# State-space gating and norm moved into the first inverse, exponents on ScalarE, base products ahead of the second chunk, and reordered feed-forward copies

## The edit

It moves operations between engines and within their queues.

- The 16 exponents of the state-space decays (subtract, then min with 0) leave VectorE. ScalarE takes them as Relu of the negated difference and an Exp with scale -1, in front of each group.
- VectorE makes the rate-scaled products (`BT`, `KT`, `RT`) one by one between steps of the state-space part, and no longer all ahead of it; `AT` goes behind the raw copy of part 3.
- Gating of the state-space output goes into the first level of the first inverse, its squares and norm sums behind it, the rates and the normed output behind levels 1 and 2. Some banks change for it.
- The base products of the second chunk are issued at the end of the first chunk. VectorE takes one of the two copies of the output `Y`; a split of memory weights (`mem_low(5)`) moves into the second inverse.
- In the feed-forward, the copies of the hidden tensor to f16 go behind the weight split of the next block.

```diff
--- before
+++ after
@@ -1203,32 +1203,21 @@
                     *mark("ssd_vector", "ssd x token-major", c))
-                if c == 0:
-                    dve.wait_ge(*at("ssd cumulative"))
-                    nc.vector.tensor_copy(cstok.rearrange("p c h -> p (c h)"), banks[4][:, 32:48]).then_inc(
-                        *mark("ssd_vector", "ssd cumulative column"))
+            dve_rwkv_bt(dve)
+            dve.wait_ge(*at("ssd cumulative"))
+            nc.vector.tensor_copy(cstok.rearrange("p c h -> p (c h)"), banks[4][:, 32:48]).then_inc(
+                *mark("ssd_vector", "ssd cumulative column"))
             dve_z(dve, 0)
             dve.wait_ge(*at("ssd bc"))
-            nc.vector.tensor_tensor(GT, quarters(5), over(const("incl"), 4), ALU.mult).then_inc(*mark("ssd_vector"))
-
-            def exponents(c, g):
-                b = (1, 2, 3, 7)[2 * c + g]
-                for i in range(4):
-                    hd = 4 * g + i
-                    nc.vector.tensor_scalar(EX[g][:, i, :], quarters(b)[:, i, :], cstok[:, c, hd:hd + 1], 0.0,
-                                            ALU.subtract, ALU.min).then_inc(
-                        *mark("ssd_vector", "ssd exponent", c, g, i))
-
+            nc.vector.tensor_tensor(GT, quarters(5), over(const("incl"), 4), ALU.mult).then_inc(
+                *mark("ssd_vector", "ssd gt"))
             for g in range(2):
                 dve.wait_ge(*at("ssd sums", 0, g))
-                dve.wait_ge(*so_far("ssd_vector"))
+                dve.wait_ge(*at("ssd cumulative column"))
                 nc.vector.tensor_tensor(dect[:, 4 * g:4 * g + 4], quarters(1 + g)[:, :, C - 1],
...
                     *mark("ssd_vector", "ssd decay exponent", g))
-                if g == 0:
-                    dve.wait_ge(*at("ssd silu", 5))
-                exponents(0, g)
-            dve_mem_low16(dve, (0,))
+            dve_rwkv_kt(dve)
             dve.wait_ge(*at("ssd decay"))
...
@@ -1238,15 +1227,11 @@
                 dve.wait_ge(*at("ssd decays", 0, g))
+                dve.wait_ge(*at("ssd gt"))
                 nc.vector.tensor_tensor(MT[g], EX[g], over(GT[:, 2 * g, :], 4), ALU.mult).then_inc(
                     *mark("ssd_vector", "ssd mt", 0, g))
-            for g in range(2):
-                if g:
-                    dve_mem_low16(dve, (1,))
-                dve.wait_ge(*at("ssd sums", 1, g))
-                dve.wait_ge(*at("ssd cexp", g))
-                dve.wait_ge(*at("ssd mt", 0, g))
-                exponents(1, g)
+            dve_rwkv_rt(dve)
+            dve_mem_low16(dve, (0, 1, 2))
             dve.wait_ge(*at("ssd state"))
...
@@ -1254,22 +1239,23 @@
                     *mark("ssd_vector", "ssd mt", 1, g))
+            dve_mem_low16(dve, (3, 4))
             mem_low(dve, 0)
-            dve_mem_low16(dve, (2, 3, 4))
             dve_z(dve, 1)
             dve_mem_low16(dve, (5, 6, 7))
-            dve.wait_ge(*at("proj1 out", 12))
-            for g in range(2):
-                dve.wait_ge(*at("ssd y", 1, g))
-                for j in range(2):
-                    i = 2 * g + j
-                    nc.vector.scalar_tensor_tensor(YS[:, i, :], XS(i), par("ssd_d", i), halves(5 + g)[:, j, :],
-                                                   ALU.mult, ALU.add).then_inc(*mark("ssd_vector"))
-                dve.wait_ge(*so_far("ssd_vector"))
-                dve.wait_ge(*at("z silu", g))
-                nc.vector.tensor_tensor(YS[:, 2 * g:2 * g + 2, :], YS[:, 2 * g:2 * g + 2, :],
-                                        zs[:, 2 * g:2 * g + 2, :], ALU.mult).then_inc(
-                    *mark("ssd_vector", "ssd gated", g))
+
+        def dve_ssd_gate(dve, g):
+
+            dve.wait_ge(*at("ssd y", 1, g))
+            for j in range(2):
+                i = 2 * g + j
+                nc.vector.scalar_tensor_tensor(YS[:, i, :], XS(i), par("ssd_d", i), halves(5 + g)[:, j, :],
+                                               ALU.mult, ALU.add).then_inc(*mark("ssd_vector"))
+            dve.wait_ge(*so_far("ssd_vector"))
+            dve.wait_ge(*at("z silu", g))
+            nc.vector.tensor_tensor(YS[:, 2 * g:2 * g + 2, :], YS[:, 2 * g:2 * g + 2, :],
+                                    zs[:, 2 * g:2 * g + 2, :], ALU.mult).then_inc(
+                *mark("ssd_vector", "ssd gated", g))
 
...
@@ -1278,32 +1264,49 @@
             for i in range(4):
-                nc.vector.scalar_tensor_tensor(mix[:, i, :], YS[:, i, :], par("ssd_norm", i), halves(5)[:, i // 2, :],
+                nc.vector.scalar_tensor_tensor(mix[:, i, :], YS[:, i, :], par("ssd_norm", i), halves(6)[:, i // 2, :],
                                                ALU.mult, ALU.mult).then_inc(*mark("ssd_vector", "mix1", i))
 
+        def act_ssd_exponents(act, c, g):
+
+            act.wait_ge(*at("ssd sums", c, g))
+            act.wait_ge(*at("ssd cumulative column"))
+            for i in range(4):
+                hd = 4 * g + i
+                nc.scalar.activation(EX[g][:, i, :], quarters((1, 2, 3, 7)[2 * c + g])[:, i, :], ACT.Relu,
+                                     bias=cstok[:, c, hd:hd + 1], scale=-1.0).then_inc(
+                    *mark("ssd_act", "ssd exponent", c, g, i))
+            act.wait_ge(*at("ssd exponent", c, g, 3))
+            nc.scalar.activation(EX[g], EX[g], ACT.Exp, scale=-1.0).then_inc(*mark("ssd_act", "ssd decays", c, g))
+
         def act_ssd(act):
+            act.wait_ge(*at("ssd silu", 7))
             for g in range(2):
                 act.wait_ge(*at("ssd decay exponent", g))
-            nc.scalar.activation(dect, dect, ACT.Exp).then_inc(*mark("ssd_act", "ssd decay"))
-            for g in range(2):
-                act.wait_ge(*at("ssd exponent", 0, g, 3))
-                nc.scalar.activation(EX[g], EX[g], ACT.Exp).then_inc(*mark("ssd_act", "ssd decays", 0, g))
+                act_ssd_exponents(act, 0, g)
+                if g == 0:
+                    act.wait_ge(*at("ssd decay exponent", 1))
+                    nc.scalar.activation(dect, dect, ACT.Exp).then_inc(*mark("ssd_act", "ssd decay"))
             for g in range(2):
...
             for g in range(2):
-                act.wait_ge(*at("ssd exponent", 1, g, 3))
-                nc.scalar.activation(EX[g], EX[g], ACT.Exp).then_inc(*mark("ssd_act", "ssd decays", 1, g))
+                act.wait_ge(*at("ssd mt", 0, g))
+                act_ssd_exponents(act, 1, g)
             act_rwkv_turn(act)
...
             nc.scalar.preload_act_table_set("sqrt_and_others")
+
+        def act_ssd_squares(act):
             for g in range(2):
...
                     *mark("ssd_act", "ssd squares", g))
+
+        def act_ssd_root(act):
             act.wait_ge(*at("ssd group total"))
-            nc.scalar.activation(group_rate, banks[2][:, 0:4], ACT.Sqrt, bias=eps[:, 4:5],
+            nc.scalar.activation(group_rate, banks[6][:, 0:4], ACT.Sqrt, bias=eps[:, 4:5],
                                  scale=1.0 / 256 / W_SCALE ** 2).then_inc(*mark("ssd_act", "ssd group root"))
...
@@ -1316,19 +1319,17 @@
                 pe.wait_ge(*at("ssd squares", g))
-                pe.wait_ge(*at("ssd exponent", 0, 1, 3))
                 for c in range(NC_):
                     for j in range(2):
-                        mm = nc.tensor.matmul(banks[2][:, 2 * g + c:2 * g + c + 1],
+                        mm = nc.tensor.matmul(banks[6][:, 2 * g + c:2 * g + c + 1],
                                               xbc[:, 2 * g + j, c * C:(c + 1) * C], ones[:, 0:1],
...
             pe.wait_ge(*at("ssd group rates"))
-            pe.wait_ge(*at("k token-major"))
             for n in range(4):
-                mm = nc.tensor.transpose(quarters(5)[:, n, :], group_rate[:, n:n + 1].broadcast_to([P, P]), ident)
+                mm = nc.tensor.transpose(quarters(6)[:, n, :], group_rate[:, n:n + 1].broadcast_to([P, P]), ident)
             mm.then_inc(*mark("ssd_pe", "ssd rates bank"))
...
@@ -1627,22 +1628,34 @@
 
-        def dve_rwkv_scaled(dve):
+        def dve_kk_unit(dve):
 
...
                                         ALU.mult).then_inc(*mark("rwkv_vector", *(("kk unit",) if i else ())))
-            dve.wait_ge(*so_far("rwkv_vector"))
+
+        def dve_rwkv_at(dve):
+            dve.wait_ge(*at("kk unit"))
             dve.wait_ge(*at("E1"))
...
                 *mark("rwkv_vector", "AT"))
+
+        def dve_rwkv_bt(dve):
+            dve.wait_ge(*at("kk unit"))
             dve.wait_ge(*at("E2"))
...
             nc.vector.tensor_tensor(flat(BT), flat(BT), flat(KK), ALU.mult).then_inc(*mark("rwkv_vector", "BT"))
+
+        def dve_rwkv_kt(dve):
+            dve.wait_ge(*at("rate scaled"))
+            dve.wait_ge(*at("k prime"))
             nc.vector.tensor_tensor(flat(E2), flat(E2), flat(KP), ALU.mult).then_inc(*mark("rwkv_vector", "KT"))
+
+        def dve_rwkv_rt(dve):
+            dve.wait_ge(*at("E1"))
```

(89 more changed lines are left out.)

## The program it belongs to

```python
# SSD: y of each chunk, from decays exp(cs_i - cs_j) on the causal part
decay_in = jnp.exp(_segsum(a))
scores = jnp.einsum("bclhn,bcshn->bhcls", Ch, Bh)
y_diag = jnp.einsum("bhcls,bcshp->bclhp", scores * decay_in, X)
...
y = _ssd_chunked(xh, dt, A, Bm, Cm) + d_skip.astype(jnp.float32)[:, None] * xh
y = y.reshape(b, T, SSD_D) * jax.nn.silu(z)                     # gating
y = y.reshape(b, T, SSD_GROUPS, SSD_D // SSD_GROUPS)
y = y * lax.rsqrt(jnp.mean(y * y, axis=-1, keepdims=True) + NORM_EPS)
return y.reshape(b, T, SSD_D) * norm_g.astype(jnp.float32)
...
# RWKV-7, one step a token
def step(S, inp):
    r_t, w_t, k_t, v_t, a_t, b_t = inp
    sa = jnp.einsum("bhij,bhj->bhi", S, a_t)
    S = S * w_t[:, :, None, :] + sa[..., None] * b_t[:, :, None, :] + v_t[..., None] * k_t[:, :, None, :]
    return S, jnp.einsum("bhij,bhj->bhi", S, r_t)
...
# feed-forward
u = _causal_dwconv(hn @ ffn_w_up[l], ffn_conv_w[l], ffn_conv_b[l])
gate, val = jnp.split(u, 2, axis=-1)
f = (jax.nn.silu(gate) * val) @ ffn_w_down[l]
```

## Baseline

| | |
|---|---|
| median time | 769.1 us |
| profiled execution, time | 765.5 us |
| profiled execution, span | 763.7 us |
| PE busy | 741.5 us, 97% |
| VectorE (DVE) busy | 559.7 us, 73% |
| ScalarE (ACT) busy | 423.1 us, 55% |
| GpSimd (POOL) busy | 61.7 us, 8% |
| line 1218 on DVE: exponents, 128x128 each, x16 | 4.5 us, mean 343 ns |

### One profiled run, no edit

One profiled execution on the slowest core, in us unless ns is written; L12 is line 12 of the kernel. 1 busy time (PEld: TensorE's weight loads), 2 busy tenths in 40 slices (PEclk: granted clock), 3 DMA queues, 4 the chain that ended last, 5 costly groups with the idle time before them and its releaser, 6 DMA issues.

```text
span 763.7 us, 16837 instructions
## 1 busy us (share of the span) xinstructions
PE 741.5 (97%) x7250; PEld 603.2 (79%) x7250; DVE 559.7 (73%) x906; ACT 423.1 (55%) x673; POOL 61.7 (8%) x104
## 2 busy tenths in 40 slices
PE   9999889889999999999999999999999999999997
PEld 7888777779868888888886777788878888865554
DVE  4799977663978999998666986899766576663443
ACT  6699452222664666667555763297554566653442
POOL 0000123030021011101002000002002000000000
PEclk9999989999999999999999999999999999999999
DMA  9990252111393456545791563338336065555101
GB/s 320 397 369 22 90 213 99 40 61 56 118 323 111 154 180 219 220 169 201 244 389 46 191 247 116 111 112 329 113 111 221 1 221 222 221 220 180 70 1 55
DMA packets 67145, 129.47 MB, mean 170 GB/s; under 512 B 3968, under 2 KB 28032, under 8 KB 66816
## 3 DMA queue, kind: packets, MB, share of 16 engines
q1 hardware_dynamic: 66032, 126.07, 45.4%
q0 software_dynamic: 320, 1.64, 0.6%
q10 hardware_dynamic: 720, 0.70, 0.3%
HBM read 127.35 MB, written 1.05 MB: 168 GB/s over the span
## 4 chain that ended last, share of the span: by engine, by line
PE 65%; DVE 20%; ACT 9%; DMA 3%; issue 2%; SPq 0%; DVEq 0%
PE bank L590 19%; PE bank L706 14%; PE bank L2971 11%; DVE arena L541 8%; DVE arena L2274 3%; PE bank L2361 3%; PE bank L1437 3%; DMA ring<-in_w_in_dram 3%; PE bank L809 2%; PE bank L700 2%; ACT arena L532 2%; PE bank L1456 1%; PE bank L2842 1%; PE bank L2823 1%; PE bank L1694 1%
## 5 line engine op out<-in xcount | busy, mean ns | idle before, releaser
L541 DVE SCALAR_TENSOR_TENSOR arena<-ring,arena 128x1024 f16<-128x1024 f32 x194 | 228.3, 1221 | 71.1 <-ACT arena L532 70.8
L590 PE MATMUL bank<-hg,arena 128*128 128x256 f16 x2496 | 276.1, 273 | 0.9 <-DVE arena L541 0.9
L590 PEld LDWEIGHTS bank<-hg,arena 128*128 128x128 f16 x2496 | 243.0, 98 | 33.3 <-issue 3.1
L532 ACT ACTIVATE arena<-ring 128x1024 f16<-128x1024 f32 x194 | 191.9, 1043 | 88.1 <-PE bank L2971 37.6
L2971 PE MATMUL bank<-arena 128*128 128x512 f16 (+1 forms) x480 | 83.6, 336 | 0.0
L2971 PEld LDWEIGHTS bank<-arena 128*128 128x128 f16 x480 | 47.0, 98 | 36.1
L706 PE MATMUL bank<-arena 128*128 128x256 f16 x528 | 58.2, 273 | 0.2 <-DVE arena L541 0.2
L706 PEld LDWEIGHTS bank<-arena 128*128 128x128 f16 x528 | 51.5, 98 | 6.8 <-issue 0.9
L706 PE MATMUL bank<-mix,arena 128*128 128x256 f16 x480 | 52.9, 273 | 0.0
L706 PEld LDWEIGHTS bank<-mix,arena 128*128 128x128 f16 x480 | 47.0, 98 | 5.7
L590 PE MATMUL bank<-xv,arena 128*128 128x256 f16 x336 | 37.4, 273 | 0.0
(11 more groups left out here) (404 smaller groups left out, 943.1 us busy)
## 6 DMA issues: line engine op xcount, KB each, us to landing
ring<-in_w_in_dram SPq DMA_DIRECT2D x12, 2048.0 KB, 9.9
ring<-in_ffn_w_up_dram SPq DMA_DIRECT2D x22, 1024.0 KB, 7.5
ring<-in_w_ff_dram SPq DMA_DIRECT2D x8, 2048.0 KB, 8.9
ring<-in_w_ff_dram SPq DMA_DIRECT2D x16, 1024.0 KB, 6.1
ring<-in_ffn_w_down_dram SPq DMA_DIRECT2D x11, 1024.0 KB, 6.1
ring<-in_w_out_dram SPq DMA_DIRECT2D x8, 1024.0 KB, 7.4
ring<-in_w_xk_dram SPq DMA_DIRECT2D x2, 2048.0 KB, 11.6
ring<-in_w_xv_dram SPq DMA_DIRECT2D x2, 2048.0 KB, 8.2
```

The costliest lines, as they stand in the source:

```text
L532: nc.scalar.activation(quarter(halves_of(chunk)[0], chunk, q), quarter(slot(*chunk), chunk, q), ACT.Copy, scale=W_SCALE).then_inc(*mark("w ...
L541: nc.vector.scalar_tensor_tensor(quarter(halves_of(chunk)[1], chunk, q), quarter(slot(*chunk), chunk, q), W_SCALE, quarter(halves_of(chunk ...
L590: mm = nc.tensor.matmul(out_, weight[a][:, k, cols], src[:, k, b, :], start=(first and i == 0), stop=(last and i == 2), skip_group_check=True)
```

## A guess before measuring

PE, busy 741.5 of 763.7 us, was taken as the bound, so only its waits and slow clock could yield. Gains of 5 and 2 us less 2 us of new waits gave 764 us from 769.1, range 758.5 to 769.5.

## On the chip

Run time stayed within half a per cent, up by 0.5%.

The kernel after the change takes 772.25 us in the median (768.24 to 774.11, 20 executions), against 767.4 us before (20 executions). The ratio is 1.005 with a 95% interval of 1.0034 to 1.0066: it is slower by half a per cent. The profiled execution of after took 772.46 us with a span of 770.6 us, 6.9 us more than before. PE is busy for 745.6 us (741.5 before), so 4.1 us of the 6.9 are PE being busy for longer with the same matmuls, and 2.8 us are idle time. The profiled execution of before (765.5 us) was a quick one, so the profiles differ by 2 us more than the medians.

What follows compares the result with a forecast made beforehand.

Steps and rivals of the forecast that it cites:

- 5 us of waits removed: State-space stage and inverses: waits on vector work, gated-output squares, second output copy, first X lose about 5 of 6.6 us.
- 2 us given back by the clock: Behind the waits at 110 and 154 us, matmuls at reduced clock speed up as holes shrink: 2 us back.
- third term: First inverse: two gatings of about 1.6 us each between steps with 1.5 to 2.5 us filler add about 2 us waits.
- The term of about 1 us for the chunk boundary: Chunk's output copied on two engines, with second chunk's base products meanwhile: about 1 us of a 1.5 us wait goes.
- Counting the feed-forward as zero: Feed-forward: three-product matmuls hardly wait, so the reordered copies there gain zero.
- The way to the other side: Inverse loses at each level what inserted work takes (3.2 us gating, 1.6 us end), more slow clock: 774 us; slower 0.08.

## Afterwards

### Why the prediction was wrong

I forecast 764 us from 769.1 by three terms: 5 us of waits removed, 2 us given back by the clock, 2 us of new waits in the first inverse. The kernel became slower instead, 772.25 us against 767.4, or 4.9 us. The main cause is the move of gating and norm into the first inverse, the stage of level after level in which bursts of 12 matmuls and some small jobs (the filler) keep PE busy between the steps. With that part undone the kernel took 766.45 us, within the noise of before; with that part alone it took 771.02 us against 767.45, a ratio of 1.0049 (1.003 to 1.0068). The step that failed is the third term: I put the new waits of the inverse at 2 us, and the inverse grew by 6.7, from 28.99 to 35.69 us. The other two terms brought much less than I had counted.

- That some 5 us of waits would go, first those of the state-space part and its norm, was right for their lines and wrong for the time. Three waits of 2.0, 1.8 and 1.5 us are gone; the one for the first X of the second inverse, which I had counted in part, is 1.2 us and was 1.3. PE ends the state-space part 2.65 us earlier, but its next products need VectorE's copy of the last gate tile. VectorE starts that at 101.76 us before and at 101.66 after: it lost 4.5 us of exponents, and was given four operations for the scaled products, which used to stand ahead of the state-space part and take 5.8 us in their new places (1.21, 1.22, 1.23 and 2.12), and a wait of 2.0 us for ScalarE, which now makes exponents before the decay. So PE's pause there grew from 0.5 to 3.1 us. I had priced what left VectorE's queue, and not followed the queue to the operation that PE waits for next.
- The term of 2 us for new waits in the inverse was mis-sized. I compared two gatings of 1.6 us with PE's filler, as if the inverse alone stood behind them. What waited was the filler: the bonus sum of level 1 needs four products on ScalarE, and they stood in its queue behind squares that wait for the second gating. That held PE for 2.8 to 3.3 us in each kernel that had the gating inside and the bonus behind it, read as 2.67 us of issue and 0.16 for ScalarE, as 1.73 and 1.57, as 1.60 and 1.69, or as 3.29 at one place. With the bonus products ahead of the squares that wait was gone.
- A second limit was hidden beside it: PE stops for 1.1 to 2.8 us at fixed places of its program, with nothing in the profile that it waits for. With only a load of 4 MB held back until level 2 the stop at 110 us was gone and the kernel took 773.52 us; with only the bonus products moved ahead it took 770.67 us; with both edits it took 768.48 us and the inverse fell from 35.69 to 30.31 us. The intervals of these times overlap, so it is the traces that show the two limits, and that a full set of DMA engines makes the stops was not shown: the second inverse has such stops, 1.40 us in before and 1.29 in after, with no load in flight.
- Two microseconds back from the clock was right for the second inverse and wrong in sign for the first. In the second, where I had read 0.63, the mean clock rose from 0.95 to 1.00 and PE's busy time fell by 1.2 us. In the first inverse the time at half clock rose from 7.0 to 20.7 us, and PE's busy time from 26.74 to 32.71 us; that is 6.0 of the 6.7 us that the inverse lost. 17.3 us of it followed the hole at 110 us. The norm sums alone, 16 matmuls, took 3.4 us there, and 3.0 before.
- The term of about 1 us for the chunk boundary was right: between the level-64 step and the second inverse PE gained 1.3 us, and that stretch is 18.5 to 18.9 us in the six kernels with this part of the change and 19.8 in the two without. At the end of the second chunk it lost 1.7 us again. VectorE's new copy of the output waits for the last product of the chunk, and the scaling of the last keys, for which the output projection waits, stood behind it. With the two exchanged the wait was zero and the kernel took 768.17 us, a ratio to before of 1.0008 (0.9987 to 1.0029), though its gating was still inside the inverse. So the loss is not fixed by the gating alone: that costs 3 to 4 us, which the rest of the change can about pay back once this wait is gone.
- Counting the feed-forward as zero was right: 561.5 and 561.7 us from the split half of the output projection on.
- The way to the other side that I named, 774 us by an inverse that loses at each level what is put into it, came near in its number and in the slow clock, and not in its mechanism: PE waited for its filler, behind ScalarE, and not for the steps of the inverse. I gave a slower kernel 8 chances in 100.

What stays open is how much of the slow clock belongs to each hole. The kernel with the keys exchanged has the same order of work in its first inverse as after and spent 10.4 us of it at half clock in its profile, where after spent 20.7, with a hole of 1.60 us and one of 1.69 where after has one of 2.67. Its ten executions fall in two kinds, at a mean clock of 0.983 and of 0.988 to 0.992, so the length of such a stretch is not set by the program alone.

### What to carry to other kernels

When work is moved into a gap, look at who stands behind it in every queue that it passes, not only at the engine that gets it: an operation that needs nothing of it, but comes after it in order, can be the one that feeds the filler. When a wait in a full engine's trace is removed, follow the queue to the next thing that the engine waits for, and compare the start of that in sum; if it does not move, the gain is a new hole. When a copy is given to another engine, look at what stood behind that place in the new queue. And in a stage that is a chain of short steps, price a hole with the slow clock that can follow it.

### What the runs showed of the hardware

Holes inside a row of matmuls that wait for nothing. In four kernels PE stopped after the tenth of the same 12 matmuls (1.08 to 2.67 us), in each with the load in flight at a DMA share of 1.0 or just above; with the load held back it did not stop there, and stopped for 1.39 and 2.23 us in level 3 instead, where the load then was. But a load is not needed. In the second inverse all kernels but one stop inside such a burst for 1.0 to 1.4 us with a DMA share of 0.00, and before has the same load in its first inverse and no such stop there. PE's timeline in after shows how the stops are spaced:

```profile
161.86 0.43 PE L1758 MATMUL bank<-arena 32*32 32x16 f32 x30 [0.22 <-issue]
162.42 0.73 PE L1773 MATMUL bank<-arena 32*32 32x16 f32 x64
163.08 1.48 PE L1438 MATMUL bank<-xk,mix 128*128 128x256 f16 x12
164.49 0.37 PE L1758 MATMUL bank<-arena 32*32 32x16 f32 x22
165.59 0.55 PE L1758 MATMUL bank<-arena 32*32 32x16 f32 x42 [0.72 <-issue]
...
172.86 0.49 PE L1438 MATMUL bank<-xk,sqs 128*128 128x256 f16 x3 [1.29 <-issue]
```

From one stop to the next PE runs 30, 64, 12 and 22, or 128 matmuls, each with a weight load of its own: 256 instructions. The next two distances are 128 and 127 matmuls, and the two holes of the kernel with the bonus products first are 128 apart. A late fetch of PE's own instructions fits this; that it is one was argued from place and spacing, not seen. The Trainium skill ("Runtime: NRT & Kernel Launch", Instruction fetch mechanics) says that each engine's sequencer fetches its instructions in blocks of 256 through a DMA queue of its own, at a cost "mostly hidden". The holes here, up to 2.8 us with a load about and up to 1.4 without one, show it not hidden, if that is what they are.

VectorE beside GpSimd. In after, two operations of VectorE (line 1381) take 2.97 us while GpSimd runs one product; just behind, without GpSimd, two take 0.86 us (VectorE's and GpSimd's timelines):

```profile
97.64 2.97 DVE L1381 SCALAR_TENSOR_TENSOR xk<-ring,params,xk 128x256 f16<-128x256 f32 x2
...
102.26 0.86 DVE L1381 SCALAR_TENSOR_TENSOR xk<-ring,params,xk 128x256 f16<-128x256 f32 x2
```

```profile
97.89 2.43 POOL L2108 TENSOR_TENSOR arena<-arena 128x1024 f32<-128x1024 f32 x1 [2.50 <-DVE arena L1240]
```

The Trainium skill ("SBUF — State Buffer", Who interferes with whom) says that an operation of VectorE with both inputs in SBUF contends with one of GpSimd that reads SBUF, and that the ports they share are an exclusive lock. The trace agrees: 2.1 us lost beside an operation of 2.43. This lies right on the way to the copy for which PE waits 3.1 us, in before too (three operations in 3.37 us beside GpSimd, three in 1.26 us right behind).
